# Down-projection with the next tile's first RG-LRU channel pair inside it, and a last down-projection by chunk

## The diff under test

For tiles 5, 6 and 7 (`ahead` is 1) channel pair 0 is projected, convolved, gated, scanned and kept in the down-projection of the tile before; only its product with the gate branch stays in round 0. It has its own space (`y_aT`, and the free one of `hTw` and `regB`). In these tiles round r then handles pair r + 1, and round 3 has no pair. The weights of group ("lx", 0) are loaded once more in each of these tiles. In the down-projection of tile 7 the second half of the columns is done chunk by chunk in banks 4 to 7, with sums, reciprocal root and residual update of each chunk behind it. The orders of many pieces in the programs of TensorE, ScalarE and VectorE are changed, in the prefix tiles and after w_out as well; those hunks are mostly left out here.

```diff
--- before
+++ after
...
 
+    quad_a = y_aT[:, :, :].rearrange("p c t -> p (c t)").bitcast(F32).rearrange("p (a t) -> p a t", t=T)
+    quad_h = [hTw[:, :, :].rearrange("p c t -> p (c t)")[:, 0:8 * T].bitcast(F32).rearrange("p (a t) -> p a t", t=T),
+              regB[:, :].bitcast(F32).rearrange("p (a t) -> p a t", t=T)]
+
     tally = Tally()
     up, on = tally.up, tally.on
...
-
-    def xcf(ch):
-        return gen[:, 8 + 2 * ((ch // 2) % 2) + ch % 2, :]
+    def ahead(ti):
+        return 1 if ti > F0 else 0
+
+    def xcf2(ti, p):
+        return quad_a[:, 0:2, :] if p < ahead(ti) else two_at(8 + 2 * (p % 2))
+
+    def xcf(ti, ch):
+        return xcf2(ti, ch // 2)[:, ch % 2, :]
 
     def lru_pair(ti, p, k):
+        if p < ahead(ti):
+            return quad_a[:, 2:4, :] if k == 2 else quad_h[(ti - 1) % 2][:, 2 * k:2 * k + 2, :]
         return lru_odd[k] if ti < F0 and p % 2 else two_at(2 * k)
 
     def lru_r(ti, ch):
...
         return ap.rearrange("p (a t) -> p a t", a=2) if ti == F0 else ap
+
+    def dn_bank(ti, h, j):
+        return bank[j + 4 * h] if ti == NT - 1 else bank[j]
 
     def dw1(j):
...
-            pr = 1 - ch % 2
+            pr = (3 if ch // 2 < ahead(ti) else 1) - ch % 2
             take(2 * pr, ("ri", ti, ch), ("lx_t", ti, ch))
             take(2 * pr + 1, ("ri1", ti, ch), ("lx_t", ti, ch))
             pe.wait_ge(*on("bd"))
...
         def ffn_down(ti):
             nx = ti + 1
             if nx == NT:
-                for h in range(2):
+                for kb in range(3):
+                    down_block(ti, 0, kb)
+                ws = [weights(ti, "dn", 1, kb)[1] for kb in range(3)]
+                for j in DOWN_J:
+                    take(4 + j, ("dn", ti, 1, j), ("dn_w", ti, 1, j))
                     for kb in range(3):
-                        down_block(ti, h, kb)
+                        for k8 in range(8):
+                            mm = pe.do.matmul(dn_bank(ti, 1, j), fT[:, kb * 8 + k8, j * 128:(j + 1) * 128], ws[kb][:, k8, :],
+                                              start=(kb == 0 and k8 == 0), stop=(kb == 2 and k8 == 7))
+                    mm.then_inc(*up("p_ffn", "dn", ti, 1, 2, j))
                 return
             if ti == F0:
                 down_block(ti, 0, 0)
...
                 xb_pair(nx, 0, wb)
+                ak, aw = weights(nx, "lx", 0)
+                lx_pair(nx, 0, aw, 3)
+                tally.same(("w_free", ak), ("lx", nx, 0))
                 down_block(ti, 0, 2)
                 decays(nx, 4)
                 xb_pair(nx, 1, wb)
                 down_block(ti, 1, 1)
                 xb_pair(nx, 5, wy)
                 tally.same(("w_free", ky), ("xb", nx, XB_PAIRS[5][0]))
+                ri(nx, 1)
+                ri(nx, 0)
                 down_block(ti, 1, 2)
                 return
+            ak, aw = weights(nx, "lx", 0)
+            lx_pair(nx, 0, aw, 3)
+            tally.same(("w_free", ak), ("lx", nx, 0))
             kb, wb = weights(nx, "xb", 2)
             xb_pair(nx, 0, wb)
             down_block(ti, 0, 0)
...
             xb_pair(nx, 1, wb)
             tally.same(("w_free", kb), ("xb", nx, XB_PAIRS[1][0]))
             down_block(ti, 0, 1)
-            sums(nx, 6)
+            ri(nx, 0)
+            ri(nx, 1)
             kx, wx = weights(nx, "xb", 0)
             xb_pair(nx, 2, wx)
+            sums(nx, 6)
             down_block(ti, 0, 2)
             ky, wy = weights(nx, "xb", 1)
             xb_pair(nx, 4, wy)
...
             z_chunk(ti, 0, 0, zk0, zw0, 2)
             z_chunk(ti, 1, 0, zk0, zw0, 3)
             lk, lw = weights(ti, "lx", 0)
-            lx_pair(ti, 0, lw, 0)
+            lx_pair(ti, ahead(ti), lw, 0)
+            if ti > F0:
+                tally.same(("w_free", lk), ("lx", ti, 2))
             z_chunk(ti, 2, 0, zk0, zw0, 2)
             z_chunk(ti, 3, 0, zk0, zw0, 3)
...
+            to_tokens(ti, 1, ssd_at())
+            ri(ti, 2 * ahead(ti) + 1)
             if ti == F0:
                 y_T(ti - 1, 3)
+            ri(ti, 2 * ahead(ti))
             to_tokens(ti, 2, ssd_at())
+            to_tokens(ti, 3, ssd_at())
             y_off(ti, 0)
-            to_tokens(ti, 3, ssd_at())
-            ri(ti, 1)
             yk, yw = weights(ti, "ly", 0)
             ly_pair(ti, 0, yw, 1)
             gk, gw = weights(ti, "mg", 0)
...
             y_diag(ti, 0)
             for r in range(3):
-                if r == 1:
+                if r == 1 - ahead(ti):
                     lk, lw = weights(ti, "lx", 1)
-                lx_pair(ti, r + 1, lw, 0)
-                tally.same(("w_free", lk), ("lx", ti, 2 * r + 2))
+                if r + 1 + ahead(ti) < 4:
+                    lx_pair(ti, r + 1 + ahead(ti), lw, 0)
+                    tally.same(("w_free", lk), ("lx", ti, 2 * (r + 1 + ahead(ti))))
                 state_in(ti, r)
                 front(ti, r + 1)
                 if r == 1:
                 tally.same(("w_free", gk), after("mg", ti, r + 1))
                 y_off(ti, r + 1)
                 y_T(ti, r)
-                ri(ti, 2 * r + 3)
-                ri(ti, 2 * r + 2)
+                if r + 1 + ahead(ti) < 4:
+                    ri(ti, 2 * (r + 1 + ahead(ti)))
+                    ri(ti, 2 * (r + 1 + ahead(ti)) + 1)
                 y_diag(ti, r + 1)
             state_in(ti, 3)
...
             act.wait_ge(*on("lx", ti, 2 * p))
             act.wait_ge(*on("hc_l", ti))
             act.wait_ge(*on(*lx_gens(ti, p)))
-            if p >= 2 and MODES[ti] == "F":
+            if p - 2 >= ahead(ti) and MODES[ti] == "F":
                 act.wait_ge(*on("lx_yb", ti, p - 2))
             for ch in (2 * p, 2 * p + 1):
-                ACT(xcf(ch), bank[b + ch % 2], AF.Identity, scale=cvec[:, O_CWL + ch * 4 + 3:O_CWL + ch * 4 + 4],
+                ACT(xcf(ti, ch), bank[b + ch % 2], AF.Identity, scale=cvec[:, O_CWL + ch * 4 + 3:O_CWL + ch * 4 + 4],
...
                     act.wait_ge(*on("ri", ti, ch - 4))
                 elif ti > 0:
                     act.wait_ge(*on("ri", ti - 1, ch + (6 if ti > F0 else 4)))
-                ACT(xcb_of(ti, ch), xcf(ch), AF.Copy).then_inc(*up("a_lru", "xcb", ti, ch))
+                ACT(xcb_of(ti, ch), xcf(ti, ch), AF.Copy).then_inc(*up("a_lru", "xcb", ti, ch))
 
         def lru_gates(ti, p):
             for ch in (2 * p, 2 * p + 1):
                 b = where["ri", ti, ch]
                 act.wait_ge(*on("ri", ti, ch))
-                if ti >= F0 and p > 0:
+                if p < ahead(ti):
+                    pass
+                elif ti >= F0 and p > ahead(ti):
                     act.wait_ge(*on("lx_sc", ti, ch - 2))
                 elif ti >= F0:
                     act.wait_ge(*on("lx_sc", ti - 1, 7))
...
             for r in range(4):
-                lru_exps(ti, r)
+                if r + ahead(ti) < 4:
+                    lru_exps(ti, r + ahead(ti))
+                if r + 1 + ahead(ti) < 4:
+                    lx_in(ti, r + 1 + ahead(ti))
+                y_square(ti, r)
                 if r < 3:
-                    lx_in(ti, r + 1)
-                y_square(ti, r)
+                    state_out(ti, r)
                 y_r(ti, r)
                 if r < 3:
                     seg_exps(ti, r + 1)
-                    lx_cast(ti, r + 1)
-                    state_out(ti, r)
+                if r + 1 + ahead(ti) < 4:
+                    lx_cast(ti, r + 1 + ahead(ti))
+                if r < 3:
                     ly_out(ti, r + 1)
                     gates_out(ti, r + 1)
+                if r + 1 + ahead(ti) < 4:
+                    lru_gates(ti, r + 1 + ahead(ti))
+                if r < 3:
                     y_T_out(ti, r)
-                    lru_gates(ti, r + 1)
...
-                xb_out(nx, 1)
+                xb_in(nx, 5)
+                lru_gates(nx, 0)
+                lru_exps(nx, 0)
+                xb_out(nx, 5)
                 xb_out(nx, 2)
-                xb_out(nx, 4)
-                xb_in(nx, 5)
                 down_square(ti, 1, *DOWN_J)
                 xb_out(nx, 3)
-                xb_out(nx, 5)
+                xb_out(nx, 4)
             else:
                 dt_out(nx)
                 xb_in(nx, 0)
+                lx_in(nx, 0)
+                dt_log(nx)
+                xb_out(nx, 0)
                 decays_out(nx)
-                dt_log(nx)
                 xb_in(nx, 1)
-                xb_out(nx, 0)
-                xb_out(nx, 1)
+                lx_cast(nx, 0)
+                lru_gates(nx, 0)
                 xb_in(nx, 2)
-                down_square(ti, 0, 3)
-                down_square(ti, 0, 0)
                 down_square(ti, 0, 2)
                 down_square(ti, 0, 1)
-                xb_in(nx, 4)
+                down_square(ti, 0, 0)
+                down_square(ti, 0, 3)
+                xb_out(nx, 1)
                 xb_out(nx, 2)
                 xb_in(nx, 3)
+                xb_out(nx, 3)
+                xb_in(nx, 4)
                 xb_in(nx, 5)
```

(157 more changed lines are left out.)

53 lines of the change are left out of this document (22 added, 31 removed).

## What the kernel has to compute

```python
def rglru_mixer(u_y, u_x, ...):              # the part that the change moves
    gate = gelu(u_y)
    xc = causal_dwconv(u_x, conv_w, conv_b)  # 4 taps
    r = sigmoid(blockdiag(xc, wr) + br); i = sigmoid(blockdiag(xc, wi) + bi)
    log_a = -LRU_C * r * softplus(-lam)
    a = exp(log_a); bx = sqrt(-expm1(2 * log_a)) * i * xc
    h[t] = a[t] * h[t-1] + bx[t]             # scan over the sequence
    return h * gate
def reference(x, ...):
    h = rmsnorm(x); u = h @ w_in             # split into z | xBC | dt | ly | lx | gates
    y_a = ssd_mixer(u_z, u_xbc, u_dt, ...)   # Mamba-2, chunked scan, gated RMSNorm
    y_b = rglru_mixer(u_ly, u_lx, ...)
    merged = sigmoid(g_a) * (y_a @ p_a) + sigmoid(g_b) * (y_b @ p_b)
    x = x + rmsnorm(merged @ w_out)
    h = rmsnorm(x)
    up = causal_dwconv(h @ w_ffn_up)         # 3 taps
    return x + rmsnorm((gelu(up_gate) * up_val) @ w_ffn_down)
```

## Baseline

| what | value |
|---|---|
| time, median of 3 (lowest to highest) | 1796.13 us (1794.5 to 1797.25) |
| the profiled execution | 1781.95 us, span 1780.4 us |
| PE busy | 1460.2 us (82%) |
| DVE busy | 1217.3 us (68%) |
| ACT busy | 1121.2 us (63%) |
| POOL busy | 197.6 us (11%) |
| chain that ended last | PE 55%, DVE 18%, issue 13%, ACT 10% |
| table loads of ScalarE | x110, 1283 ns each |
| granted TensorE clock, cores | 0.925 to 0.929 |

### One profiled run, no edit

How to read it: one execution, slowest core, us unless ns; L and a number is a source line. 1 busy time by engine, 2 the same in 40 slices (tenths; PEclk the granted TensorE clock), 3 DMA queues, 4 the chain that set the end, 5 groups by cost and what they waited for, 6 DMA issues and landing times.

```text
span 1780.4 us, 26313 instructions; the slowest of 8 cores (1775.8 to 1780.4 us)
## 1 busy us (share of the span) xinstructions
PE 1460.2 (82%) x8649; PEld 770.2 (43%) x8786; DVE 1217.3 (68%) x1762; ACT 1121.2 (63%) x1983; POOL 197.6 (11%) x257
## 2 busy tenths in 40 slices
PE   3566666756888969999788998988989899798997
PEld 2233333333444447654444544444544444345443
DVE  2578787878498457646986684669568565975862
ACT  3478797976798146536982673589367437953641
POOL 5002020200000003200000231000013200000330
PEclk9777777769899979999999999999999999999998
DMA  9999999996022523424227233432633243243342
GB/s 234 190 152 105 140 108 140 108 110 132 34 96 96 190 93 121 166 99 162 96 95 242 114 142 119 170 138 72 213 119 142 98 182 123 96 139 145 142 151 86
DMA packets 79946, 235.87 MB, mean 132 GB/s; under 512 B 5442, under 2 KB 51778, under 8 KB 60356
## 3 DMA queue, kind: packets, MB, share of 16 engines
q1 hardware_dynamic: 31828, 195.09, 30.8%
q0 software_dynamic: 47984, 39.10, 21.2%
HBM read 259.63 MB, written 47.19 MB: 172 GB/s over the span
## 4 chain that ended last, share of the span: by engine, by line
PE 55%; DVE 18%; issue 13%; ACT 10%; DMA 3%; DVEq 0%; POOL 0%; another core or an unknown queue 0%; ACTq 0%; POOLq 0%; SPq 0%
PE ps_pair L399 33%; PE ps_pair L798 8%; DVE s_gen L1559 4%; ACT s_gen L988 4%; PE ps_pair L490 3%; PE ps_pair L746 3%; DMA s_slot<-w_in 2%; DVE s_h_tok L1559 2%; DVE s_ybuf L1556 2%; DVE s_MT L1556 2%; DVE s_gen L1701 1%; PE ps_pair L632 1%; DVE s_ssm_state L1556 1%; ACT s_ya_tok L988 1%; DVE s_gen L1556 1%
## 5 line engine op out<-in xcount | busy, mean ns | idle before, releaser
L1559 DVE SCALAR_TENSOR_TENSOR s_gen<-ps_pair,s_cvec,s_gen 128x510 f32<-128x510 f32 (+3 forms) x690 | 465.7, 742 | 98.8 <-ACT s_edge L988 92.8
L399 PE MATMUL ps_pair<-s_regB,s_slot 128*128 128x512 bf16 (+1 forms) x1920 | 416.9, 373 | 27.6 <-DVE s_gen L1559 13.8
L399 PE MATMUL ps_pair<-s_hT,s_slot 128*128 128x512 bf16 (+2 forms) x1508 | 340.4, 379 | 40.3 <-DVE s_gen L1559 11.0
L988 ACT ACTIVATE s_gen<-ps_pair,s_cvec 128x512 f32<-128x512 f32 x294 | 212.1, 772 | 189.5 <-PE ps_pair L399 141.2
L399 PEld LDWEIGHTS ps_pair<-s_regB,s_slot 128*128 128x128 bf16 x1968 | 193.1, 100 | 235.6 <-issue 42.4
L399 PEld LDWEIGHTS ps_pair<-s_hT,s_slot 128*128 128x128 bf16 x1552 | 152.2, 101 | 211.8 <-issue 68.2
L2189 POOL TENSOR_TENSOR s_regA<-s_gen 128x512 bf16<-128x512 f32 x96 | 125.5, 1308 | 748.7 <-ACT s_gen L988 748.7
L798 PE MATMUL ps_pair<-s_slot,s_regA 128*128 128x512 bf16 x755 | 169.4, 382 | 3.6 <-POOL s_regA L2189 2.9
L988 ACT ACT_TABLE_LOAD x110 | 141.1, 1283 | 40.3 <-PE ps_pair L536 12.2
L988 ACT ACTIVATE s_ya_tok<-ps_pair 128x512 bf16<-128x512 f32 (+2 forms) x49 | 36.4, 743 | 182.2 <-PE ps_pair L632 89.6
L988 ACT ACTIVATE s_gen<-s_gen 128x512 f32<-128x512 f32 (+1 forms) x144 | 112.5, 781 | 16.8 <-DVE s_gen L1559 12.4
(11 more groups left out here) (217 smaller groups left out, 2105.0 us busy)
## 6 DMA issues: line engine op xcount, KB each, us to landing
s_slot<-wscr SPq DMA_DIRECT2D x145, 1024.0 KB, 5.7
s_x_tok<-x SPq DMA_DIRECT2D x36, 512.0 KB, 10.8
wscr<-w_up POOLq DMA_DIRECT2D x12, 1024.0 KB, 81.8
out<-s_x_tok SPq DMA_DIRECT2D x16, 512.0 KB, 3.3
wscr<-w_down POOLq DMA_DIRECT2D x6, 1024.0 KB, 81.2
s_slot<-w_in POOLq DMA_DIRECT2D x4, 1024.0 KB, 49.5
wscr<-w_in POOLq DMA_DIRECT2D x4, 1024.0 KB, 89.4
wscr<-s_slot SPq DMA_DIRECT2D x4, 1024.0 KB, 12.3
```

The costliest lines, as they stand in the source:

```text
L399: mm = pe.do.matmul(out, w[:, kc, co:co + 128], act_T[:, kc, cs], start=(kc == 0), stop=(kc == 7))
L988: return act.do.activation(out=out, in_=in_, func=func, **kw)
L1559: return dve.do.scalar_tensor_tensor(out=out, in0=a, scalar=s, in1=b, op0=op0, op1=op1)
```

## Measured

Slower: a run takes 1.2% more time than it did.

The kernel became slower. The ratio to the kernel before is 1.0117, 95% interval 1.0093 to 1.0142: about 1817 us (1815.28 and 1818.3) against 1795.6 us.

What follows compares the result with a forecast made beforehand. VectorE was taken to bind the rounds, TensorE the down-projections: -12 us from rounds, +6.5 us in down-projections, -5.3 us at the end, new orders nothing, about -11 us in sum; predicted 1785 us, range 1773 to 1797 us.

Steps and rivals of the forecast that it cites:

- The bound of each stage: Rounds bound by VectorE (21.12 of 21.40 us busy), ScalarE just behind; down-projection bound by TensorE (87.63 of 90 us).
- The price in the down-projections: Added projection and gate products in the down-projections of tiles 4 to 6: 4.5 us, then about 1 us each, +6.5 us.
- The hole: Tiles 5 and 6: the new projection fills 4.7 us in which a later projection sat idle for VectorE; about +1 us each.
- The strongest way to the other side: Pair 0's convolution, scan, casts delay down-projection convolutions or squares: 4 us lost per tile, no rounds gain, 1809 us; slower 0.12.
- The new orders: Changed orders of pieces in the engines' programs: put at nothing in the sum.
- The rounds: Tiles 5 to 7: 3 us from round 2 and 1 us from the tail, 4 us per tile, -12 us.
- The end: Last down-projection by chunk: six residual updates move ahead of the last matmul and the table is already there, -5.3 us.

## Review

### Why the prediction was wrong

Forecast were 11 us less; measured were about 21 us more on the slowest core, and 19 us on a core whose granted clock had no stretch at 0.81. All core times below are medians of such cores. The main cause is the pair that is done ahead: with the new orders and the chunkwise end kept and no pair done ahead, a core took 1779.8 us instead of 1796.7 us, and the kernel equalled the one before (ratio 0.9994, interval 0.9954 to 1.0034). With only tile 5's pair put back in its own rounds it took 1785.2 us, so 11.5 of the 16.9 us belong to that pair, which is done in the down-projection of tile 4. The pair ahead without the new orders was not run.

- **The bound of each stage, right.** The rounds had VectorE busy 21.12 of 21.40 us, and the down-projection TensorE 87.63 of 90 us. That window of 90 us held more than the down-projection: from its first matmul to the next z matmul TensorE was busy for 65.60 of 65.60 us (core 7), so every wait put into it counts in full.
- **The price in the down-projections, the step that failed.** It was put at 6.5 us in all: matmul time of 4.5 us in tile 4, and about 1 us each in tiles 5 and 6, where the new projection fills a hole of 4.7 us. Measured from before to after, the down-projections and the stretches ahead of those of tiles 5 and 6 together grew by 31.3 us (21.7 + 8.4 + 8.2 less 4.0 and 3.0); against the kernel with the new orders and nothing ahead it is 25.1 us. The hole was filled as forecast. But the forecast priced a chain by its matmuls and took VectorE, busy for 48.71 of 90 us, as having room. A chain of projection, convolution, cast, gate products, gates, exponentials and scan crosses six times between engines with fixed orders, and each crossing is a place to wait: in tile 4's down-projection TensorE waited 5.4 us for banks that the last x/B/C pair held and 6.9 us for a bank that VectorE would free behind the scan, and its idle time there grew from 2.7 to 18.3 us; in tile 6's it waited 2.2, 1.6 and 1.4 us where it had no wait before. With most of the chain (all but projection, convolution and cast) put behind tile 4's down-projection, and one square earlier, that stretch was 12.9 us shorter, but the z stage and rounds behind it 6.6 us longer, and the core took 1791.8 us: under half of the cost of tile 5's pair lies in its place. The Trainium skill, "TensorE: Matmul & The Clock Gate", section "Architectural detail: the array is 16× 32×32, not 1× 128×128", says that ScalarE and VectorE take their instructions strictly in order; the traces agree, as the squares of tile 4's last down-projection matmuls, which had ended at us 820.74, began on ScalarE at 825.22, behind the exponentials of a chain that nothing near needed.
- **The strongest way to the other side, right in kind.** The forecast named it: the new pair's convolution, scan and casts delay what TensorE waits for. It was given 4 us in each tile and a chance of 0.12; the three down-projections lost 21.7, 8.4 and 8.2 us.
- **The new orders, put at nothing, wrong.** Without any pair ahead they cost 6.5 us in tile 4's down-projection (78.3 against 71.8 us) and 4.2 us in tile 5's z stage and rounds (145.7 against 141.5 us), and gave back 2.3 and 1.1 us in tile 4's stretches ahead of it. Against the kernel before with only the end changed (1773.5 us) they cost 6.3 us in sum (1779.8 us). In tile 4 the cost is idle time of TensorE (2.7 us before, 8.9 us with them). In tile 5 it is slower matmuls: TensorE was busy 131.7 us there instead of 125.9 us (core 7), at a granted clock of 0.96 instead of 1.00. Which single order costs it stays open: putting one square of ScalarE back in tile 4 with the pair ahead gave 1.1 us there.
- **The rounds, right in direction, too large.** 4 us for each of three tiles were forecast. Against the kernel before, z stage and rounds gained 0.6, 1.9 and 1.9 us; against the kernel with new orders and nothing ahead 4.8, 2.6 and 3.0 us. The step that lost its convolution fell from 21.4 to 19.9 us although VectorE had 3.8 us less to do: VectorE's work was no longer the bound, ScalarE made it wait 1.76 us, and TensorE's granted clock was 0.74 in it.
- **The end, right.** 5.3 us were forecast; with the chunkwise end alone a core became 5.5 us faster, and the last stretch went from 58.5 to 53.2 us.
- **The clock, not in the sum.** It fell to half, 1.2 GHz, behind waits, as in tile 6's down-projection: 16 matmuls of 512 columns took 5.30 us behind some narrow matmuls and a wait of 1.59 us, and 3.61 us ahead of them. From us 440 on it stood at half for 104 to 117 us (cores 4 to 7), for 92 to 102 us with nothing ahead, and for 82 us in the kernel before. In the z stages and rounds of tiles 5, 6 and 7 it was 1.00 before and 0.95, 0.95 and 0.96 after (core 7). Over the whole kernel much of the loss stands in slower matmuls: for the same 8786 of them TensorE was busy 1470.3 and 1468.4 us before (cores 5 and 7), 1471.5 and 1472.1 us with the chunkwise end alone, 1483.6 and 1480.9 us with nothing ahead, and 1487.3 us on both cores after. Its idle time was 305.5 and 309.5 us before, 301.1 and 298.0 us with nothing ahead, and 312.9 and 309.9 us after. So the new orders cost busy time, and the pair ahead mostly idle time, 12 of 15.5 and 18.3 us on these cores. That new waits brought the lower clock fits what ran ahead of it; no run changed the one without the other.

### What to carry to other kernels

Work moved into a stage that another engine bounds is not priced by its share of that engine: list each crossing between engines in the moved chain, and for each one what stands behind it in the fixed orders and which banks it holds. A stage in which TensorE never stood idle (65.60 of 65.60 us) has no slack for a chain that borrows the banks that its other projections rotate through. Put the work that nothing near needs behind what frees banks, look at the busy time of the same matmuls beside the waits (a lower clock shows there and not in the waits), and time the reordering and the moved work apart: here they cost 6.3 and 16.9 us, and hid a gain of 5.5 us.

### What the runs showed that was not expected

A third level of the clock. Beside whole and half the granted clock had a level of 0.81 for about 150 us, on all four cores of die 0 in the trace of the kernel after, on cores 2 and 3 alone in the one with nothing ahead, and on none in the trace before; with it tile 4's z stage and rounds took 178.8 us instead of 164.1 us (core 2, nothing ahead). It stood from us 823 to 984 in the kernel after, but from us 480 to 642 with nothing ahead. Executions of the kernel before seem to have it too, by two cores at about 1792 us with a mean clock of 0.911 beside 1779 us at 0.925. The kernel before had a mean clock of 0.908 to 0.913 in 36 of the 128 core times compared in the first session, and in none of 48 in the second, on another chip, where no core was above 1783 us. So the same kernel has it or not by chip or session; what turns it on stays open. The Trainium skill, "TensorE: Matmul & The Clock Gate", section "Seeing it yourself", tells of a peak-current limiter that takes a whole die to 13/16; the level agrees (0.81), but here it took two cores of a die in some executions, and it came and went inside one.
